# A stacked-layer kernel on one Trainium2 core: one half of the modulation sums goes from the last unit of each layer's first gated stage to the second unit of its second gated stage

## The chip, the cores and the metric

The program runs on one core of one Trainium2 chip. The core has a matrix engine (TensorE, PE in the rows), a vector engine (VectorE, DVE), a scalar engine (ScalarE, ACT), GpSimd (POOL) and a queue engine (SyncE, SP); DMAs are issued from SP, ACT or POOL. The metric is device time of one execution in microseconds. Three runs of the kernel before took 3368.05, 3367.02 and 3374.01 us, median 3368.05 us.

## The reference

A first block (convolution, linear recurrence, attention, mixture of experts) is followed by four layers. What matters here is one layer:

```python
c_act = jax.nn.silu(c)
for i in range(DEPTH_2):                      # 4 layers, D = 1024, SEQ = 256
    mod = (c_act @ ada_w[i] + ada_b[i]).reshape(bsz, N_SUB, 3, d)    # 9 ranges of 1024
    shift, scale, gate = mod[:, :, 0], mod[:, :, 1], mod[:, :, 2]
    h = adaln(x, norm_g[i, 0], shift[:, 0], scale[:, 0])
    x = x + MACARON_W * gate[:, 0, None] * swiglu(h, ffn_w_in[i, 0], ffn_w_out[i, 0])
    h = adaln(x, norm_g[i, 1], shift[:, 1], scale[:, 1])
    ...                                       # a mixer: rwkv, mamba, window attention, rwkv
    x = x + gate[:, 1, None] * y
    h = adaln(x, norm_g[i, 2], shift[:, 2], scale[:, 2])
    x = x + MACARON_W * gate[:, 2, None] * swiglu(h, ffn_w_in[i, 1], ffn_w_out[i, 1])

def swiglu(h, w_in, w_out):
    a, b = jnp.split(h @ w_in, 2, axis=-1)
    return (jax.nn.silu(a) * b) @ w_out
```

The product `c_act @ ada_w[i]` is a vector times a 1024 by 9216 matrix, the modulation sums of this text. Its last 1024 results are the gate of the layer's second gated product, `gate[:, 2]`; nothing else in the layer reads them.

## The kernel before

Each layer has two gated stages (`glu_stage`, keys `ffn00`, `ffn01`, `ffn10` ... `ffn31`: layer, then 0 or 1) with a mixer between them. "First gated stage" is a key that ends in 0, "second" one that ends in 1. A gated stage works through 11 units of 256 hidden columns. For each unit PE makes 64 products of the up projection (L1074 and L1075, into four PSUM banks) and, one unit behind, 48 of the down projection (L1066 to L1068, which add up in four other banks). Weights are float32, and each piece of 128 by 1024 is split into a high part by ACT (L1143) and a low part by DVE (L1250) ahead of the products; three slots hold the split pieces. ACT copies half-sums out of PSUM (L1153, L1160), applies Silu (L1165) and splits the hidden values (L1171); DVE adds the copied halves to the rest (L1256, L1260), multiplies them (L1263) and makes the low half of the split (L1267). Unit 0 and unit 1 are written out, units 2 to 9 are two turns of a loop of four units (`in_turns`, L1036), and unit 10, the last, is written out again. Behind the last unit come the last down products, the scaled residual (L3882), the sums for the next norm (L759), and a barrier between stages (L1010).

Beside this, DVE makes the modulation sums of the layers, which no matrix product touches. The matrix lies in "halves" of 512 results; a half is 2 MB and is loaded as four quarters of 512 KB by four DMAs that ACT issues (`load_half`, L1193) into the same buffers each time. DVE makes each quarter's 128 sums in one pass (`sum_quarter`, L584: a multiply and accumulate over 128 by 1024, and a short read of the accumulator). ACT issues the next half's loads once DVE has finished the half before (`step`). In the loop the sums go by way of `mod_part` (L1291), in the written-out units straight to `mod_sums`. The stage's `pre` waits for all of its sums, adds the bias (L3862) and makes the gain for the next norm (L3863).

A layer has nine ranges of 1024, so 18 halves, numbered 0 to 17. A second gated stage makes halves 0 to 7 of the next layer in its eight loop units. A first gated stage makes the layer's halves 8 to 17: half 8 in unit 1, halves 9 to 16 in the loop, half 17 in unit 10. The layout of the last unit is one line:

```python
            for j in range(n - rest, n):
                unit(j, j, 2 * ranges - 1 if odd and j == n - 1 else None)
```

The order on each engine is the order in which the code is written. DVE and ACT take their instructions one after the other, so that whatever stands behind a sum waits for it. In `unit` of DVE the quarters stand behind `sum_a`: two, then the low part of the down piece (`low_part(j - 1, 5, ...)`), then two more, and after them the next unit's or the tail's `product`. In `unit` of ACT `load_half` stands between `copy_b` and the second high part.

## Time and profile before

| | us |
|---|---|
| median of three runs | 3368.05 |
| the profiled execution, first to last instruction | 3367.9 |
| PE busy | 3090.6 (92%) |
| DVE busy | 2435.7 (72%) |
| ACT busy | 1680.4 (50%) |
| `ffn00` with what leads to it, 680 to 884 us: PE busy of 204 us | 196.75 |
| the second gated stage of layer 0, 1187 to 1388 us: PE busy of 201 us | 195.64 |
| mean granted clock of PE, share of full speed | 0.931 |

The profiled execution lasted 3367.9 us from its first to its last instruction, 0.15 us less than the median of the runs; no longer time is on record for it. Start times below count from its first instruction. The four first gated stages end at about 884, 1588, 2308 and 2856 us, the four second ones at about 1386, 2106, 2655 and 3367 us. A bracket at the end of a row of the timeline gives the time that the engine had sat idle before the instruction and whose instruction ended that. In a row of the windows stand the stretch, its length, the busy time of PE, PEld (PE's weight loads), DVE, ACT and POOL with their counts, then PEclk, the DMA engines' share and GB/s. PEclk is the granted share of PE's clock, 1.00 for 2.4 GHz and 0.50 for 1.2 GHz.

### The profile page before, as it was taken

Reading aid. Unit: us, or ns where it says so; the run is one execution under the profiler, and the core shown is the slowest. Engines: PE = TensorE matmul, PEld = TensorE weight load, DVE = VectorE, ACT = ScalarE, POOL = GpSimd, SP = SyncE. Lnnn points to the kernel's source line nnn. Section 1 sums busy time; section 2 is a strip of 40 time slices with the busy share of each in tenths; the row PEclk is TensorE's granted clock in tenths of the full one; section 3 lists DMA queues with packets and bytes.
Section 4 is the critical chain, followed back from the end, with each engine's and each line's share of the span. In section 5 each row is a group of like instructions: output and inputs, shape, how many; then the busy total and the mean of one; then the engine's idle time right before and its main releaser. Section 6 shows DMA issues by size and latency. Waiting matters only on the chain. (4 is left out here: it accounts for less than half of the span.)

```text
span 3367.9 us, 58567 instructions
## 1 busy us (share of the span) xinstructions
PE 3090.6 (92%) x23849; PEld 2753.4 (82%) x23849; DVE 2435.7 (72%) x3648; ACT 1680.4 (50%) x2444; POOL 134.1 (4%) x152
## 2 busy tenths in 40 slices
PE   7679999899888899999987999999899998988899
PEld 6577777689887789898976899899689898978798
DVE  6669999778765468787577587785668788674555
ACT  4437777654552354544553445544554545442444
POOL 0010000100102000000000000000000000011000
PEclk8779999999999799999986999999899999998899
DMA  9347999767410267586430386774057687300442
GB/s 383 141 175 295 370 369 366 292 244 307 188 69 4 78 253 307 225 312 262 162 128 1 119 312 262 265 307 193 11 225 306 231 310 272 123 2 3 160 183 83
DMA packets 77517, 698.67 MB, mean 207 GB/s; under 512 B 8432, under 2 KB 12528, under 8 KB 55408
## 3 DMA queue, kind: packets, MB, share of 16 engines
q1 hardware_dynamic: 30928, 525.65, 39.7%
q10 hardware_dynamic: 42912, 157.31, 12.3%
q0 software_dynamic: 3456, 12.58, 1.0%
q8 instruction: 161, 2.64, 0.3%
q14 instruction: 60, 0.49, 0.0%
HBM read 691.31 MB, written 4.19 MB: 207 GB/s over the span
## 5 line engine op out<-in xcount | busy, mean ns | idle before, releaser
L1074 PE MATMUL banks<-u_split,w_split 128*128 128x512 f32 x2816 | 1014.9, 403 | 22.9 <-DVE u_split L1319 21.0
L1143 ACT ACTIVATE w_split<-ring 128x1024 fp32r<-128x1024 f32 x513 | 541.3, 1058 | 672.1 <-PE banks L1075 406.5
L1250 DVE TENSOR_TENSOR w_split<-ring,w_split 128x1024 fp32r<-128x1024 f32 x513 | 625.5, 1222 | 293.3 <-ACT w_split L1143 288.7
L1075 PE MATMUL banks<-u_split,w_split 128*128 128x256 f32 x2816 | 797.3, 283 | 0.0
L1074 PEld LDWEIGHTS banks<-u_split,w_split 128*128 128x128 f32 x2816 | 537.3, 191 | 158.8 <-issue 17.9
L1075 PEld LDWEIGHTS banks<-u_split,w_split 128*128 128x128 f32 x2816 | 539.7, 192 | 0.0
L1066 PE MATMUL banks<-h_split,w_split 128*128 128x256 f32 x1408 | 400.6, 285 | 7.9 <-DVE w_split L1250 7.9
L1067 PE MATMUL banks<-h_split,w_split 128*128 128x256 f32 x1408 | 400.5, 284 | 0.0
L1068 PE MATMUL banks<-h_split,w_split 128*128 128x256 f32 x1408 | 400.4, 284 | 0.0
L520 PE MATMUL banks<-bufs_split,ring_split 128*128 128x256 f32 x1376 | 397.0, 289 | 0.0
L584 DVE CUSTOM_DVE_ANT_0 bufs<-bufs 128x1024 f32<-128x1024 f32 x300 | 357.0, 1224 | 12.7 <-DVE w_split L1250 12.7
L518 PE MATMUL banks<-bufs_split 128*128 128x256 f32 x1032 | 305.0, 296 | 47.7 <-DVE ring_split L506 29.3
L2214 DVE TENSOR_TENSOR ring_split<-ring,bufs_split 128x1024 fp32r<-128x1024 f32 x240 | 292.9, 1259 | 19.6 <-ACT bufs_split L2092 19.6
L519 PE MATMUL banks<-bufs_split 128*128 128x256 f32 x984 | 286.7, 291 | 0.0
L1066 PEld LDWEIGHTS banks<-h_split,w_split 128*128 128x128 f32 x1408 | 271.9, 193 | 12.7 <-issue 8.6
L520 PEld LDWEIGHTS banks<-bufs_split,ring_split 128*128 128x128 f32 x1376 | 272.6, 198 | 0.0
L1068 PEld LDWEIGHTS banks<-h_split,w_split 128*128 128x128 f32 x1408 | 272.2, 193 | 0.0
L1067 PEld LDWEIGHTS banks<-h_split,w_split 128*128 128x128 f32 x1408 | 271.9, 193 | 0.0
L2092 ACT ACTIVATE bufs_split<-ring 128x1024 fp32r<-128x1024 f32 x240 | 250.1, 1063 | 32.4 <-PE banks L1958 29.0
L518 PEld LDWEIGHTS banks<-bufs_split 128*128 128x128 f32 x1032 | 206.8, 200 | 58.4 <-DVE ring_split L506 32.3
L506 DVE TENSOR_TENSOR ring_split<-ring,bufs_split 128x1024 fp32r<-128x1024 f32 (+1 forms) x107 | 138.8, 1302 | 132.7 <-ACT bufs_split L495 132.2
L1956 PE MATMUL banks<-bufs_split 128*128 128x512 f32 x480 | 196.0, 408 | 19.7 <-DVE ring_split L2214 19.6
(489 smaller groups left out, 4931.5 us busy)
## 6 DMA issues: line engine op xcount, KB each, us to landing
ring<-stream SPq DMA_DIRECT2D x155, 3072.0 KB, 10.9
bufs<-ada ACTq DMA_DIRECT2D x296, 512.0 KB, 10.4
bufs<-ada POOLq DMA_DIRECT2D x23, 512.0 KB, 6.7
bufs<-ada SPq DMA_DIRECT2D x3, 2048.0 KB, 16.1
ring<-stream SPq DMA_DIRECT2D x2, 2688.0 KB, 10.0
bufs<-c_rows SPq DMA_DIRECT2D x9, 512.0 KB, 4.3
ring<-stream SPq DMA_DIRECT2D x1, 2704.0 KB, 13.1
ring<-stream SPq DMA_DIRECT2D x1, 2176.0 KB, 8.9
```

The costliest lines, as they stand in the source:

```text
L518: pe.matmul(out, w_high, x_high, start=start, stop=False, skip_group_check=True)
L519: pe.matmul(out, w_high, x_low, start=False, stop=False, skip_group_check=True)
L520: return pe.matmul(out, w_low, x_high, start=False, stop=stop, skip_group_check=True)
L584: dve.tensor_tensor_reduce(w, w, c_row, 1.0, 0.0, ALU.mult, ALU.add, into).then_inc(done.sem, 1)
L1066: pe.matmul(out, w(0), x(0), start=start, stop=False, skip_group_check=True)
L1067: pe.matmul(out, w(0), x(1), start=False, stop=False, skip_group_check=True)
L1068: return pe.matmul(out, w(1), x(0), start=False, stop=stop, skip_group_check=True)
L1074: pe.matmul(bank.rearrange("p (a t) -> p a t", a=2), w_high, u_split[:, k, :, :], start=(k == 0), stop=False, skip_group_check=True)
L1075: return pe.matmul(bank[:, 0:SEQ], w_low, u_split[:, k, 0, :], start=False, stop=(k == KC - 1), skip_group_check=True)
L1143: nc.scalar.activation(w_split[:, slot, 0, :], piece(j, b), ACT.Copy).then_inc(high.sem, 1)
L1250: e = nc.vector.tensor_tensor(w_split[:, slot, 1, :], piece(j, b), w_split[:, slot, 0, :].bitcast(F32), ALU.subtract)
L2214: dve.tensor_tensor(low_piece(j, b), piece(j, b), w_high[number % 4].bitcast(F32), ALU.subtract)\
```

## The change

Half 17 of each layer is no longer made in unit 10 of the first gated stage but in unit 1 of the second one, where `odd` is now 1 too. `glu_stage` takes an `ada` of three parts: the half for unit 1 (`carried`), the first half for the loop, and how many the loop makes. In `ffn31`, which made no sums before, this adds one half, and with it the load of `c` (L1059), its Silu (L1211) and the wait for it. The bias of the last four columns of sums moves too, from `adaln_gain` into the second stage's `pre`: one more small DVE instruction there, and 36 columns in place of 40 in the first stage. The other halves keep their units. The changed kernel's lines from the middle of `glu_stage` on have numbers higher by 2, those of `layer_ffn` by up to 7.

```diff
-        layer, range0, ranges = ada or (0, 0, 0)
-        half0 = 2 * (6 + 9 * layer + range0)
+        carried, half1, loop_halves = ada
+        halves = len(carried) + loop_halves
...
-        ada_turns = min(turns, ranges // 2)
+        ada_turns = loop_halves // 4
         rest = n - 2 - 4 * turns
-        odd = ranges % 2
-        assert ranges == 2 * ada_turns + odd and (not odd or rest)
-        column0 = range0 * KC
+        odd = len(carried)
+        assert loop_halves == 4 * ada_turns and ada_turns <= turns and odd <= 1
+        first_half = carried[0] if carried else 0
+        half_of = lambda k: first_half if isinstance(k, int) else k + (half1 - odd)
+        column_of = lambda half: 4 * ((half - 2 * 6) % 18)
...
             for j in range(n - rest, n):
-                unit(j, j, 2 * ranges - 1 if odd and j == n - 1 else None)
+                unit(j, j, None)
...
-            if ranges:
+            if halves:
                 sync.dma_start(c_row, core.c_rows[1:2, :].to_broadcast([P, D])).then_inc(c_loaded.sem, c_loaded.count(16))
...
-                                  core.ada[bass.ds(k + half0, 1), :, q * D:(q + 1) * D].rearrange("a p n -> p (a n)"))\
+                                  core.ada[bass.ds(half_of(k), 1), :, q * D:(q + 1) * D].rearrange("a p n -> p (a n)"))\
...
-                dve.wait_ge(step.sem, step.at(8 * ranges))
+                dve.wait_ge(step.sem, step.at(4 * halves))
...
-        made = (slice(0, EARLY_RANGES * KC), slice(EARLY_RANGES * KC, 9 * KC))[sub]
+        made = (slice(0, EARLY_RANGES * KC), slice(EARLY_RANGES * KC, 9 * KC - 4))[sub]
...
+    here = 2 * (6 + 9 * i)
 
     def pre(dve, link):
+        if s:
+            late = slice(9 * KC - 4, 9 * KC)
+            link(dve.tensor_tensor(core.mod[:, late], core.mod_sums[:, late], core.col(f"ada_b{i}")[:, late], ALU.add))
         link(dve.tensor_scalar(core.half_gate[:], gate, 0.5, None, ALU.mult))
...
-              ada=None if last else (i + 1, 0, EARLY_RANGES) if s else (i, EARLY_RANGES, 9 - EARLY_RANGES), shift=shift, early=early, pre=pre,
+              ada=((here + 17,), 0 if last else here + 18, 0 if last else 2 * EARLY_RANGES) if s else
+              ((here + 2 * EARLY_RANGES,), here + 2 * EARLY_RANGES + 1, 17 - 2 * EARLY_RANGES - 1), shift=shift, early=early, pre=pre,
```

First place: DVE in unit 10, the last unit, of `ffn00`. L584 is a quarter's pass (an `ISA` row with `bufs`) and its accumulator's read (the row that only writes `mod_sums`); L1256 is `sum_a`, L1250 a low part, L1260 and L1263 the product's two steps. Before:

```order
L1256 TENSOR_TENSOR bufs<-banks,bufs 128x512 [waits raw_copied]
L584 ISA bufs,mod_sums<-bufs 128x1024 [waits ada_loaded0]
L584 ISA mod_sums 128x1
L584 ISA bufs,mod_sums<-bufs 128x1024 [waits ada_loaded1]
L584 ISA mod_sums 128x1
L1250 TENSOR_TENSOR w_split<-ring,w_split 128x1024 [waits w_high]
L584 ISA bufs,mod_sums<-bufs 128x1024 [waits w_low,ada_loaded2]
L584 ISA mod_sums 128x1
L584 ISA bufs,mod_sums<-bufs 128x1024 [waits ada_loaded3]
L584 ISA mod_sums 128x1
L1260 TENSOR_TENSOR bufs<-banks,bufs 128x512 [waits evacuated]
L1263 TENSOR_TENSOR bufs<-bufs 128x512 [waits glu_silu,bonus_sums]
```

The same place in the changed kernel:

```order
L1258 TENSOR_TENSOR bufs<-banks,bufs 128x512 [waits raw_copied]
L1252 TENSOR_TENSOR w_split<-ring,w_split 128x1024 [waits w_high]
L1262 TENSOR_TENSOR bufs<-banks,bufs 128x512 [waits w_low,evacuated]
L1265 TENSOR_TENSOR bufs<-bufs 128x512 [waits glu_silu,bonus_sums]
L1269 TENSOR_TENSOR h_split<-bufs,h_split 128x512 [waits h_high]
L1252 TENSOR_TENSOR w_split<-ring,w_split 128x1024 [waits w_high] x2
```

The eight rows of the four quarters are gone, and nothing else moved. The three other first gated stages differ in the same way.

Second place: DVE in unit 1 of `ffn01`; the loop begins at L1036 (L1038). Before:

```order
L1250 TENSOR_TENSOR w_split<-ring,w_split 128x1024 [waits w_high] x3
L1256 TENSOR_TENSOR bufs<-banks,bufs 128x512 [waits raw_copied]
L1250 TENSOR_TENSOR w_split<-ring,w_split 128x1024 [waits w_high]
L1036 UNCONDITIONAL_BRANCH [waits w_low]
L1036 ISA
```

In the changed kernel:

```order
L1252 TENSOR_TENSOR w_split<-ring,w_split 128x1024 [waits w_high] x3
L1258 TENSOR_TENSOR bufs<-banks,bufs 128x512 [waits raw_copied]
L584 ISA bufs,mod_sums<-bufs 128x1024 [waits ada_loaded0]
L584 ISA mod_sums 128x1
L584 ISA bufs,mod_sums<-bufs 128x1024 [waits ada_loaded1]
L584 ISA mod_sums 128x1
L1252 TENSOR_TENSOR w_split<-ring,w_split 128x1024 [waits w_high]
L584 ISA bufs,mod_sums<-bufs 128x1024 [waits w_low,ada_loaded2]
L584 ISA mod_sums 128x1
L584 ISA bufs,mod_sums<-bufs 128x1024 [waits ada_loaded3]
L584 ISA mod_sums 128x1
L1038 UNCONDITIONAL_BRANCH
```

The same eight rows now stand here, as they do in unit 1 of the first gated stages of either kernel. The other second gated stages get them too.

Third place: ACT at the start of unit 1 in `ffn31`. L1165 is the Silu of the hidden values, L1211 that of `c`, L1193 (L1195) the issue of a half's four loads. Before:

```order
L1153 ACTIVATE bufs<-banks 128x512 [waits piece_used]
L1165 ACT_TABLE_LOAD [waits gate_sums]
L1165 ACTIVATE bufs<-bufs 128x512 [waits unit_loaded2]
L1143 ACTIVATE w_split<-ring 128x1024 [waits piece_used]
L1160 ACTIVATE bufs<-banks 128x512 [waits piece_used]
L1143 ACTIVATE w_split<-ring 128x1024 [waits piece_used]
```

In the changed kernel:

```order
L1155 ACTIVATE bufs<-banks 128x512 [waits piece_used]
L1213 ACT_TABLE_LOAD
L1213 ACTIVATE bufs<-bufs 128x1024 [waits c_loaded]
L1167 ACTIVATE bufs<-bufs 128x512 [waits gate_sums,unit_loaded2]
L1145 ACTIVATE w_split<-ring 128x1024 [waits piece_used]
L1162 ACTIVATE bufs<-banks 128x512 [waits piece_used]
L1195 DMA bufs<-ada 128x1024 [waits ada_step]
L1195 DMA bufs<-ada 128x1024 x3
L1145 ACTIVATE w_split<-ring 128x1024 [waits piece_used]
```

The four issues stand between `copy_b` (L1160, L1162) and the second high part; that holds for all four second gated stages. In `ffn31` alone the Silu of `c` is new as well, and the table load no longer waits for `gate_sums`.

## Rows read from the trace of the kernel before

**Rows 1.** The page: its head and the busy row of PE.
```profile
span 3367.9 us, 58567 instructions
...
PE 3090.6 (92%) x23849; PEld 2753.4 (82%) x23849; DVE 2435.7 (72%) x3648; ACT 1680.4 (50%) x2444; POOL 134.1 (4%) x152
```
**Rows 2.** Timeline of PE, `ffn01`, no sums in its last unit: start us, us, engine.
```profile
1369.54 0.28 PE L1066 MATMUL banks<-h_split,w_split 128*128 128x256 f32 x1
...
1381.30 0.27 PE L759 MATMUL banks<-consts_sb,bufs 128*128 128x1 f32 x1
```
**Rows 3.** The same of `ffn00`, with sums in its last unit; idle before in brackets.
```profile
864.08 0.28 PE L1066 MATMUL banks<-h_split,w_split 128*128 128x256 f32 x1
...
871.88 0.36 PE L1066 MATMUL banks<-h_split,w_split 128*128 128x256 f32 x1 [1.89 <-DVE w_split L1250]
...
879.44 0.27 PE L759 MATMUL banks<-consts_sb,bufs 128*128 128x1 f32 x1
```
**Rows 4.** Timeline of DVE in the tails of `ffn00` (first row) and `ffn01`.
```profile
867.45 0.68 DVE L1260 TENSOR_TENSOR bufs<-banks,bufs 128x512 f32<-128x512 f32 x1
...
1370.37 0.69 DVE L1260 TENSOR_TENSOR bufs<-banks,bufs 128x512 f32<-128x512 f32 x1 [1.14 <-ACT bufs L1160]
...
1373.43 2.36 DVE L1250 TENSOR_TENSOR w_split<-ring,w_split 128x1024 fp32r<-128x1024 f32 x2 [0.26 <-ACT w_split L1143]
```
**Rows 5.** Windows in the last down products of `ffn00` and `ffn30`; PEclk after POOL.
```profile
873.00:876.00 3.00, 3.00 (x17) 3.00 (x16) 1.76 (x4) 0.32 (x1) 0.00 (x0) 0.53 0.27 115
2846.00:2849.00 3.00, 3.00 (x27) 3.00 (x26) 2.19 (x5) 0.32 (x1) 0.00 (x0) 1.00 0.03 14
```
**Rows 6.** Timeline of PE, the same places of `ffn10`, `ffn20` and `ffn30`.
```profile
1567.90 0.28 PE L1066 MATMUL banks<-h_split,w_split 128*128 128x256 f32 x1
...
1583.22 0.27 PE L759 MATMUL banks<-consts_sb,bufs 128*128 128x1 f32 x1
...
2287.32 0.28 PE L1066 MATMUL banks<-h_split,w_split 128*128 128x256 f32 x1
...
2303.04 0.27 PE L759 MATMUL banks<-consts_sb,bufs 128*128 128x1 f32 x1
...
2836.52 0.28 PE L1066 MATMUL banks<-h_split,w_split 128*128 128x256 f32 x1
...
2850.37 0.27 PE L759 MATMUL banks<-consts_sb,bufs 128*128 128x1 f32 x1
```
**Rows 7.** Waits of PE over the whole span: us in total, times, longest us.
```profile
PE banks L1066 <- DVE w_split L1250: 7.9, 4, 2.2
```
**Rows 8.** Timeline of ACT and PE in unit 1 of `ffn30`, then PE of `ffn01`.
```profile
2670.27 1.80 ACTq L1193 DMA_DIRECT2D bufs<-ada  x4
...
2672.12 1.06 ACT L1143 ACTIVATE w_split<-ring 128x1024 fp32r<-128x1024 f32 x1 [1.25 <-issue]
...
2674.49 0.50 PE L1074 MATMUL banks<-u_split,w_split 128*128 128x512 f32 x1 [0.24 <-DVE w_split L1250]
...
1204.56 0.47 PE L1074 MATMUL banks<-u_split,w_split 128*128 128x512 f32 x1
```
**Rows 9.** DMA issues: unit 1 of `ffn30`, unit 2 of `ffn11`; KB, us to landing.
```profile
bufs<-ada ACTq DMA_DIRECT2D x4, 512.0 KB, 5.7
...
bufs<-ada ACTq DMA_DIRECT2D x4, 512.0 KB, 12.8
```
**Rows 10.** Timeline of DVE, unit 1 of `ffn30`; window of unit 1 in `ffn01`.
```profile
2680.41 1.21 DVE L584 CUSTOM_DVE_ANT_0 bufs<-bufs 128x1024 f32<-128x1024 f32 x1
...
1208.00:1210.00 2.00, 2.00 (x13) 1.72 (x12) 1.84 (x2) 0.72 (x1) 0.00 (x0) 1.00 0.03 8
```
**Rows 11.** Timeline in unit 1: PE and ACT of `ffn31`, ACT of `ffn30`.
```profile
3185.02 0.47 PE L1074 MATMUL banks<-u_split,w_split 128*128 128x512 f32 x1 [0.41 <-DVE w_split L1250]
...
3180.74 1.28 ACT L1165 ACT_TABLE_LOAD   x1 [1.45 <-DVE bufs L1256]
...
2667.22 1.06 ACT L1211 ACTIVATE bufs<-bufs 128x1024 f32<-128x1024 f32 x1
```
**Rows 12.** Timeline of DVE in `ffn01`, bias and first residual.
```profile
1376.23 0.19 DVE L3862 TENSOR_TENSOR mod<-mod_sums,cols_sb 128x32 f32<-128x32 f32 x1
...
1379.10 3.23 DVE L3882 SCALAR_TENSOR_TENSOR x_sb<-banks,half_gate,x_sb 128x256 f32<-128x256 f32 x8 [1.15 <-PE banks L1068]
```

More of the change, by code:

```diff
@@ L979, in pair_norm_stage, with glu_stage @@
     core.end_stage()
-def glu_stage(core, key, n, src, residual, ada=None, shift=None, early=0, pre=None, then=None, next_key=None, ahead=None):
+def glu_stage(core, key, n, src, residual, ada, shift=None, early=0, pre=None, then=None, next_key=None, ahead=None):
     nc = core.nc
@@ L1208, in _ @@
             copy_a(0, 0)
-            if ranges:
+            if halves:
                 act.wait_ge(c_loaded.sem, c_loaded.at(16))
@@ L1238, in _ @@
             for quarter in ada_loaded:
-                quarter.made += 32 * ranges
+                quarter.made += 16 * halves
         if after:
@@ L1284, in edge_column @@
             def edge_column(k, q):
-                at = column0 + 4 * k + q
+                at = column_of(half_of(k)) + q
                 return core.mod_sums[:, at:at + 1]
@@ L1290, in keep_turn @@
                 dve.wait_ge(step.sem, step.at(turn * 16 + (16 + 4 * odd)))
-                dve.tensor_copy(core.mod_sums[:, bass.ds(turn * 16 + (column0 + 4 * odd), 16)], core.mod_part[:])\
+                dve.tensor_copy(core.mod_sums[:, bass.ds(turn * 16 + column_of(half1), 16)], core.mod_part[:])\
                     .then_inc(kept.sem, 1)
@@ L1337, in _ @@
             sum_a(0, 0)
-            if ranges:
+            if halves:
                 dve.wait_ge(c_ready.sem, c_ready.at(1))
@@ L1390, in _ @@
             h_low.made += n
-            step.made += 8 * ranges
+            step.made += 4 * halves
             core.freed.made += n
```

## The prediction, made before the changed kernel ran

> **What bounds the kernel now.** I read the page first: PE is busy for 3090.6 of 3367.9 us [rows 1]. In the gated stages it is the bound, unit after unit, and work of DVE, ACT or the DMA queues costs nothing there unless PE stops for it. So I looked next for PE's stops at the two places the change touches, the last unit of a first gated stage and the second unit of a second one, in the timeline of PE. The reader is to see a start and an end of the same work in two kinds of stage. From the first down product after the last up product to the first small sum of the next norm (L759) PE has 96 down products to do. In `ffn01`, whose last unit holds no sums, that takes 1381.30 - 1369.54 = 11.76 us without a stop [rows 2]. In `ffn00` it takes 879.44 - 864.08 = 15.36 us, with a stop of 1.89 us before the second 48 [rows 3].
>
> The timeline of DVE says why. The product's first step (L1260) starts 1370.37 - 1369.54 = 0.83 us after PE's down products begin in `ffn01`, and DVE had sat idle before it; in `ffn00` it starts 867.45 - 864.08 = 3.37 us after, straight behind a quarter's sums [rows 4]. It is 2.54 us late. Behind it in the same queue stand the hidden values' split and the low parts of the last two weight pieces, for which PE's second 48 products wait. In `ffn01` the first of these low parts is done at about 1373.43 + 1.18 = 1374.6 us, and PE wants it at half of its 11.7 us, about 1375.4: 0.8 us to spare [rows 2, 4]. 2.54 less 0.8 is 1.7, near the 1.89 seen.
>
> The stop explains only half of the 3.60 us. In the window behind it PE ran at a granted clock of 0.53, so nearly all of it at 1.2 GHz, having stood still for 1.89 us just before [rows 5]; that is the other 1.71 us.
>
> **The change part by part.** Removed, four times: the four quarters of the last unit and their loads. The three other first gated stages take 1583.22 - 1567.90 = 15.32, 2303.04 - 2287.32 = 15.72 and 2850.37 - 2836.52 = 13.85 us for the same work [rows 6]. The view of the waits counts four stops at this line in the whole program, 7.9 us in total and 2.2 the longest, one for each first gated stage [rows 7]. In `ffn30` the clock stayed at 1.00 in the products behind the stop [rows 5], and so it lost less. Against 11.76 us the four lose 3.60 + 3.56 + 3.96 + 2.09 = 13.21 us. Bounds of this gain: at least the stops, 7.9 us, if the clock is lost in any case; at most 4 times the largest, 3.96, so 15.8 us. I take 13.2, since the stages without these sums show the clean 11.76 us with the same instructions. Next late would be the low part with its 0.8 us to spare, which stays in time.
>
> The rest of the tail (residual, squares, sums, barrier) follows PE, and so moves up with it. The two pieces that ACT and DVE prepare for the mixer wait for the last hidden split, not for PE, and move up by 2.5 us or more.
>
> Added, four times: in unit 1 of the second stage ACT issues four loads. Unit 1 of `ffn30` holds such a half in the same place: the issue takes 1.80 us, the high part behind it starts late, and PE stops for 0.24 us; `ffn01` has no stop of note at its start of unit 1 [rows 8]. The four quarters of DVE (1.2 us each) cause no other stop of PE there. I take 0.30 us a stage, the stop and a little for the matmuls behind it; bounds 0.0 and 0.7. The loads must land before DVE comes to them: in `ffn30` the first quarter's pass begins 2680.41 - 2670.27 = 10.14 us after the issue, and such loads landed in 5.7 us [rows 8 to 10], 4.4 us to spare. In a second gated stage the DMA engines are idle at that time (share 0.03) [rows 10].
>
> In `ffn31` the Silu of `c` is new, 1.06 us of ACT. Before it, ACT's table load there waited 1.45 us for DVE and PE stopped for 0.41 us [rows 11]. The load now no longer waits; 1.45 us earlier pays for 1.06 us of Silu, and I set the gain of about 0.3 us against the 0.30 us of the issue: nothing for `ffn31`, bounds -0.4 and +1.1. The wait for `c` itself hides behind the whole of unit 0.
>
> The small bias add in the second stages' `pre` costs about 0.2 us with its semaphore, 0.19 us by its like; DVE has 1.15 us idle ahead of the residual [rows 12], which covers it. If that cover were gone it would cost 0.2 us four times.
>
> Sum: -13.2 + 3 x 0.30 + 0.0 = -12.3 us on the profiled execution's 3367.9 us. The median of the runs is 3368.05, practically the same, and gives **3355.8 us**.
>
> A rule that bears on this: the Trainium skill, TensorE: Matmul & The Clock Gate, section HAM oscillation (how this bites in real kernels), takes only idle gaps longer than these to cost PE its clock. The trace disagrees at 873 to 876 us (0.53) and agrees at 2846 to 2849 us (1.00). By the rule the change would bring back the stops alone, -7.9 + 0.9 = -7.0 us; by the trace, -12.3.
>
> **The rivals.** *Only the stops come back.* The half-speed stretch in `ffn00` may belong to something that stays, and just falls elsewhere. For it: `ffn30` had the same stop without the lost clock. Against it: `ffn01` ran all 96 products at full pace. It gives 3368.05 - 7.9 + 0.9 = 3361.0 us.
>
> *The clock falls otherwise behind the shift.* Each stage start behind a moved tail runs partly at half speed, and where that stretch lies against dense products can change. One stretch more or less is worth about 1.7 us, as in `ffn00`; two of them give 3352.4 or 3359.2 us. The Trainium skill, TensorE: Matmul & The Clock Gate, section What's actually happening, has the gate sampling on its own time and not from the kernel's start, which fits three stages losing 1.7 and one 0.2.
>
> *The gain is eaten before the next stage.* If the end of the stage waited for something other than PE, the last ring transfer or the pieces made ahead for the mixer, the added 0.9 us alone would show: 3369 us. For it: nothing in the rows; against it: the chain residual, sums, barrier hangs on PE.
>
> *Slower: the carried half lands late.* In unit 2 of `ffn11`, next to a ring transfer, loads of a half took 12.8 us instead of 5.7 [rows 9]. If they did so in unit 1 of the second stages, DVE would stand 12.8 - 10.1 = 2.7 us in front of the low parts behind its sums, PE would stop for up to as long, and a stop of this size took 1.7 us of clock with it: 4.4 us in each of four stages, 17.6 in all, so +5.3 us, 3373 us. It decides from 3.1 us a stage, which is 1.4 us of stop, a landing after 11.5 us; from a landing after about 13.2 us the kernel would be slower by over 0.2%. For it: one such time in the trace. Against it: the DMA engines are idle there. The Trainium skill, DMA: Bandwidth & Descriptors, section Issuing engines are not separate DMA queues, says that queues of all engines share the same 16 DMA engines and interleave; the 5.7 and 12.8 us agree, and without a ring transfer beside them the loads should be quick.
>
> **How the numbers follow.** The forecast 0.62, only the stops 0.13, the clock otherwise 0.14, the gain eaten 0.07, the late landing 0.04. The range reaches from below 3352.4 to above 3361.0: 3351 to 3362 us. A measurement of this kernel tells 0.2%, 6.7 us, from no change. Faster by more is the forecast, the clock case and about half of the stops case, whose 7.0 us lie at that bound: 0.82. Within 0.2%: the other half, the eaten gain and a part of the late landing, 0.15. Slower: 0.03.
>
> **What would show it.** After the change: the group at L1068 (L1066 before) without its 7.9 us of idle time; from the first of the last 96 down products to the first small sum 11.8 us in all eight gated stages, at a clock of 1.00; the product's first step within 0.9 us of that start; in unit 1 of the second gated stages a stop of PE of about 0.24 us and loads that land in about 6 us; no table load that waits in `ffn31`. Wrong would make it: a stop of PE that stays at that line, a first stage whose end does not move up by 2 to 4 us, a stop of over 1 us in a second stage's unit 1 or 2, or a mixer that takes longer by what its start has won.

## The result, and the profile of the changed kernel

Four runs of each kernel on one chip: 3353.66 us (3348.29 to 3357.08) against 3367.53 us (3366.09 to 3374.01), a ratio of 0.995 with a 95% interval of 0.9936 to 0.9965. By the ratio the kernel became faster by 16.8 us, somewhere between 12 and 22; the two medians lie 13.9 us apart. Three further sets in the experiments bring the changed kernel to 21 executions, with a mean of 3355.1 us, against 118 of the kernel before with a mean of 3369.5: **14.5 us faster, give or take 1.5**. Single executions scatter much more than the means: 3348 to 3361 us for the one kernel, 3356 to 3377 for the other.

The page of the changed kernel (its profiled execution took 3357.08 us) begins so, with the groups that answer to [rows 1]; the last number of a group is PE's idle time ahead of it:

```profile
span 3355.3 us, 58574 instructions
PE 3087.2 (92%) x23849; PEld 2749.8 (82%) x23849; DVE 2436.8 (73%) x3652; ACT 1681.3 (50%) x2445; POOL 134.3 (4%) x152
L1068 PE MATMUL banks<-h_split,w_split 128*128 128x256 f32 x1408 | 398.3, 283 | 0.0
L1076 PE MATMUL banks<-u_split,w_split 128*128 128x512 f32 x2816 | 1017.4, 404 | 23.7 <-DVE u_split L1321 21.0
```

The idle time at the down products is 0.0. PE made the same 23849 products. The span fell by 12.6 us and PE's busy time by 3.4; it is not the same, since a product at half clock is busy for longer. The tail of `ffn00`, from the first of the last down products to the first small sum, in the timeline of PE:

```profile
869.46 0.28 PE L1068 MATMUL banks<-h_split,w_split 128*128 128x256 f32 x1
881.23 0.27 PE L759 MATMUL banks<-consts_sb,bufs 128*128 128x1 f32 x1
```

That is 11.77 us, against 15.36 in [rows 3], and the six others that end in such a sum show 11.75 to 11.77 too; `ffn31` has no sum behind it, and its 96 products take as long as the others'. DVE behind it (start, duration, what it is; the bracket is its own idle time):

```profile
870.30 0.69 DVE L1262 TENSOR_TENSOR bufs<-banks,bufs 128x512 f32<-128x512 f32 x1 [1.14 <-ACT bufs L1162]
873.36 2.36 DVE L1252 TENSOR_TENSOR w_split<-ring,w_split 128x1024 fp32r<-128x1024 f32 x2 [0.26 <-ACT w_split L1145]
879.02 3.23 DVE L3888 SCALAR_TENSOR_TENSOR x_sb<-banks,half_gate,x_sb 128x256 f32<-128x256 f32 x8 [1.20 <-PE banks L1070]
```

The product's first step starts 0.84 us after the down products, where it started 3.37 us after them [rows 4]; DVE has idle time ahead of it, and the low parts and the residual follow in time. The clock in the products that ran at 0.53 in [rows 5], as windows (the columns are those of [rows 5]):

```profile
873.00:876.00 3.00, 3.00 (x27) 3.00 (x27) 2.51 (x4) 3.00 (x4) 0.00 (x0) 1.00 0.97 418
```

In unit 1 of the second stages the added half shows, here in `ffn01` of the changed kernel: ACT issues four loads, its high part is late, PE stops, and DVE comes to the first quarter 10.18 us after the issue begins.

```profile
1205.45 1.80 ACTq L1195 DMA_DIRECT2D bufs<-ada  x4
1207.30 1.06 ACT L1145 ACTIVATE w_split<-ring 128x1024 fp32r<-128x1024 f32 x1 [1.25 <-issue]
1209.67 0.50 PE L1076 MATMUL banks<-u_split,w_split 128*128 128x512 f32 x1 [0.24 <-DVE w_split L1252]
1215.63 1.22 DVE L584 CUSTOM_DVE_ANT_0 bufs<-bufs 128x1024 f32<-128x1024 f32 x1
```

In the view of DMA issues this stretch has the four loads with 5.6 us to landing (5.9 in `ffn31`):

```profile
bufs<-ada ACTq DMA_DIRECT2D x4, 512.0 KB, 5.6
```

Over the whole program the waits (total, times, longest) of the changed kernel hold one line on the weight pieces:

```profile
PE banks L1076 <- DVE w_split L1252: 2.3, 8, 0.4
```

The kernel before has two: beside the 7.9 us of [rows 7] there is one at the up products. In another profile of it (called before_fourth below) they are:

```profile
PE banks L1066 <- DVE w_split L1250: 7.9, 4, 2.2
PE banks L1074 <- DVE w_split L1250: 1.5, 5, 0.5
```

**Where the first pair of profiles differs.** Cut at the starts and ends of the stages, their 12.6 us are these parts. Everything before the first gated stage is +5.1, the four tails -13.2, units 0 and 1 of the second stages +3.2 and of the first +0.7, the four stretches from a first stage's end to the second's start (mixers) -8.8, and the rest +0.2, with rounding. So only the tails agree with the forecast's terms; two large numbers stand beside them in code that the change left alone. Before the first gated stage the kernels are the same, and yet it starts at 682.03 us in the one and at 687.17 in the other. The first row is of the kernel before, the second of the changed one:

```profile
682.03 0.49 ACT L868 ACTIVATE u_split<-bufs,mod 128x256 fp32r<-128x256 f32 x1
```

```profile
687.17 0.49 ACT L868 ACTIVATE u_split<-bufs,mod 128x256 fp32r<-128x256 f32 x1
```

The windows say what differs there. The stretch of 60 us from 120 us on, before and then changed; the number behind POOL's is the clock:

```profile
120.00:180.00 60.00, 40.72 (x188) 28.91 (x189) 41.02 (x85) 27.34 (x68) 9.26 (x17) 0.70 0.38 137
```

```profile
120.00:180.00 60.00, 40.50 (x167) 27.46 (x168) 41.74 (x85) 27.39 (x67) 9.29 (x17) 0.65 0.33 117
```

PE was busy as long and did 21 products fewer, since it had 0.65 of its clock and not 0.70. The third mixer, 2303.04 to 2457.20 us before and 2297.64 to 2448.14 changed, has the same 922 products in 154.2 and in 150.5 us, again with another clock:

```profile
2303.04:2457.20 154.16, 139.10 (x922) 115.75 (x922) 88.97 (x189) 82.15 (x193) 2.21 (x3) 0.88 0.20 77
```

```profile
2297.64:2448.14 150.50, 135.79 (x922) 113.59 (x922) 89.00 (x189) 82.25 (x192) 2.20 (x3) 0.90 0.21 79
```

The experiments ask three things: whether DVE's order alone makes the stop and its lost clock, what the added half costs, and whether the mixers' 8.8 us belong to the change.

### The profile page after: what moved, and what is told of

Read it like the earlier page. It is cut to its first block and busy times, and to the rows that moved or that the text cites. A ratio compares the mean times of both kernels' runs of the same rounds, so it can differ in the third digit from the quotient of the medians.

```text
span 3355.3 us, 58574 instructions
## 1 busy us (share of the span) xinstructions
PE 3087.2 (92%) x23849; PEld 2749.8 (82%) x23849; DVE 2436.8 (73%) x3652; ACT 1681.3 (50%) x2445; POOL 134.3 (4%) x152
## 3 DMA queue, kind: packets, MB, share of 16 engines
q10 hardware_dynamic: 42912, 157.31, 12.4%
## 5 line engine op out<-in xcount | busy, mean ns | idle before, releaser
L584 DVE CUSTOM_DVE_ANT_0 bufs<-bufs 128x1024 f32<-128x1024 f32 x300 | 357.0, 1225 | 12.0 <-DVE w_split L1252 12.0
```

The source lines that it names most:

```text
L584: dve.tensor_tensor_reduce(w, w, c_row, 1.0, 0.0, ALU.mult, ALU.add, into).then_inc(done.sem, 1)
```

## The experiments

"Tails" is the sum over the four first gated stages from the first of the last down products to the first small sum; "mixers" the sum from those ends to the starts of the second stages; "second units" the sum over the second stages from the first up product to the first down product, which is units 0 and 1. All are read from the one profiled execution of each kernel. The ratio is to the kernel before, on the same chip.

### Each half alone: head_only, tail_only, and both kernels again

head_only, on the changed kernel, makes half 17 in both places, and so has the second stage's part of the change without the first's gain:

```diff
-        carried, half1, loop_halves = ada
-        halves = len(carried) + loop_halves
+        carried, half1, loop_halves, *tail = ada
+        halves = len(carried) + loop_halves + len(tail)
...
-                unit(j, j, None)
+                unit(j, j, 9 if tail and j == n - 1 else None)
...
-              ((here + 2 * EARLY_RANGES,), here + 2 * EARLY_RANGES + 1, 17 - 2 * EARLY_RANGES - 1), shift=shift, early=early, pre=pre,
+              ((here + 2 * EARLY_RANGES,), here + 2 * EARLY_RANGES + 1, 17 - 2 * EARLY_RANGES - 1, here + 17), shift=shift, early=early, pre=pre,
```

> The kernel with both: half 17 is made in the last unit of the first gated stage and once more in the second unit of the second one, so the result is the same and the four added halves stand alone. By the ledger of the prediction this costs 0.9 us over the kernel before (3 x 0.30, nothing in ffn31); by the trace of the changed kernel, which shows second units longer by 0.54, 1.26, 0.65 and 0.79 us, up to 3.2 us. Rival, that the added halves bring the time down by moving the mixers against PE's clock: some us faster than before. The four tails of the first gated stages should keep their stops of about 1.9 us and their 13.9 to 15.7 us from first down product to first small sum.

tail_only makes half 17 nowhere, and its output lacks these sums; the bias add in `pre` stays, with the bias in the place of the sums:

```diff
...
-              ada=((here + 17,), 0 if last else here + 18, 0 if last else 2 * EARLY_RANGES) if s else
+              ada=((), 0 if last else here + 18, 0 if last else 2 * EARLY_RANGES) if s else
```

> Half 17 is made nowhere: the last four columns of each layer's last gate hold the bias alone, that part of the computation is left out. By the ledger the time is before less 13.2 us (all four tails at 11.76 us, no stop, no half-speed stretch in them). If the measured gain of the change, some 14 to 17 us, holds more than the tails and comes from earlier mixers, this kernel should gain as much or more, 15 to 18 us, with the mixers shorter in every execution; if it is drawn anew each time, the mixers of this profile will differ from both others by a few us in either direction.

after_again is the changed kernel, before_again the kernel before, neither with an edit.

> The changed kernel once more, unchanged, for a second profile and a narrower ratio. Theory of the ledger: 12.3 us faster than before, with tails of 11.76 us; what goes beyond differs between the two profiles of this same kernel by several us (first block 687 us in one, maybe 682 in the other; the three mixers behind ffn10, ffn20, ffn30 not all shorter again). Rival, that the change itself shortens the mixers by 8.8 us through the clock: these three stretches are again 322.9, 150.5 and 316.3 us.

> The kernel before once more, for a second profile of it. Ledger: the four tails again 15.3 to 15.7 us or, where the clock does not fall, about 13.9, with stops of 1.9 to 2.3 us; the first block and the mixers differ from the first profile by up to several us. Rival, that the mixers' length is fixed by the program: 325.0, 154.2 and 319.3 us again behind ffn10, ffn20 and ffn30, and a first block of 682 us. The ratio to the kernel before should be 1 within its interval, which tells what an interval is worth.

| | ratio, interval | mean of runs, less before's | tails | mixers | second units |
|---|---|---|---|---|---|
| head_only | 0.9999 (0.9989 to 1.0009) | +0.6 | 59.93 | 1107.3 | 104.90 |
| tail_only | 0.9943 (0.9929 to 0.9956) | -19.7 | 47.03 | 1099.7 | 103.07 |
| after_again | 0.9964 (0.9952 to 0.9977) | -13.7 | 47.02 | 1099.7 | 105.23 |
| before_again | 1.0002 (0.9994 to 1.0011) | +0.3 | 58.81 | 1108.3 | 103.49 |

With half 17 back in the last unit the four stops return, in the waits of head_only:

```profile
PE banks L1068 <- DVE w_split L1252: 7.5, 4, 1.9
```

The whole gain therefore comes from the first stage's part. The added half is not settled by these times: it costs 0.6 us where the stops stay, and 5 to 6 where they are gone, each with some 3 us either way. And the mixers fell into two groups, near 1108 us with the stop and 1100 without it, which looked like a property of the kernels.

### The quarters behind the low parts: two_behind, one_behind

If the stop comes from DVE's order, it goes when DVE makes the last quarters after the last low parts, with every load, sum and issue left where it was. This is the kernel before, with quarters 3 and 4 of the last unit moved:

```diff
+            behind = []
...
-                ada(2)
-                ada(3)
+                for q in (2, 3):
+                    if isinstance(ada_half, int) and j == n - 1 and q >= 2:
+                        behind.append(lambda q=q: ada(q))
+                    else:
+                        ada(q)
...
+            for ada_late in behind:
+                ada_late()
```

> The kernel before with one thing changed: in the last unit of the first gated stages the third and fourth quarter's passes of DVE stand behind the last low parts in place of ahead of the product; all four loads and all sums remain where they were. If the stop comes from DVE's order, the stop of PE is gone with the loads still there, the product starts 0.8 to 0.9 us after the first down product, and the tails take about 11.8 us from down product to first small sum, plus about 1 us since bias, gain and residual now wait for the two passes: 12.8 us, so 10 us faster than before. Rival, that the loads or their issue on ACT in the tail are what hurts: stops and tails stay as before.

one_behind has `q >= 3` there, and so moves the fourth quarter alone.

> The same with only the fourth quarter's pass behind the low parts, so that the product is late by one pass in place of two: 2.54 - 1.15 = 1.4 us, less 0.8 us to spare, a stop of PE of about 0.65 us. If a stop of any size costs the clock with it, the tails take 11.8 + 0.65 + 1.7 = 14.1 us; if a short one costs only itself, 12.4 us, so 4 x 2.7 = 10 us faster than before.

Measured: two_behind 0.9978 (0.9968 to 0.9989), tails 13.03, 13.02, 13.38 and 13.01 us; one_behind 0.9966 (0.9953 to 0.998), tails 13.07, 13.06, 13.43 and 13.06. DVE of two_behind in `ffn00`, and PE's first small sum:

```profile
867.23 2.36 DVE L1250 TENSOR_TENSOR w_split<-ring,w_split 128x1024 fp32r<-128x1024 f32 x2 [0.25 <-ACT w_split L1143]
869.79 1.23 DVE L584 CUSTOM_DVE_ANT_0 bufs<-bufs 128x1024 f32<-128x1024 f32 x1 [0.19 <-DVE w_split L1250]
...
873.99 3.22 DVE L3889 SCALAR_TENSOR_TENSOR x_sb<-banks,half_gate,x_sb 128x256 f32<-128x256 f32 x8
```

```profile
876.16 0.27 PE L759 MATMUL banks<-consts_sb,bufs 128*128 128x1 f32 x1 [1.36 <-POOL bufs L733]
```

The stop is gone with all loads in place, so the loads and ACT's issues have no part in it. But the residual starts 1.3 us late behind the two passes (10.85 us after the first down product, where it started 9.56 us after it in the changed kernel), PE waits 1.36 us at the end, and the tails lose 1.25 to 1.62 us against 11.76 again. Behind the low parts too there is no room for two passes. In one_behind a short stop stays. PE in `ffn00`, and the clock in the products behind it:

```profile
875.87 0.35 PE L1066 MATMUL banks<-h_split,w_split 128*128 128x256 f32 x1 [0.74 <-DVE w_split L1250]
```

```profile
876.50:879.50 3.00, 3.00 (x27) 3.00 (x26) 2.67 (x7) 0.81 (x1) 0.00 (x0) 1.00 0.82 352
```

A stop of 0.74 us cost no clock, 1.00 behind it and so 2.4 GHz; the four took 3.3 us in all, the longest 1.1. The tail of 13.07 us is still longer than the 12.4 that was expected of a stop that costs only itself. One more part is a wait at its end, 0.44 us for the residual behind the one pass that was moved:

```profile
882.28 1.16 PE L759 MATMUL banks<-consts_sb,bufs 128*128 128x1 f32 x9 [0.44 <-POOL bufs L733]
```

By means, two_behind gains 8.2 and one_behind 10.7 us on the kernel before, with 3 to 4 us either way, against 7.2 and 7.0 us that their tails are below 59.6, the average with the stop (worked out below).

### The stop without the half: stop_alone

Was it something of the moved half that gave time back outside the tails? stop_alone is the changed kernel, the half made in the second stages, with four idle passes of DVE in the last unit at the place of the old sums, without loads and issues:

```diff
-                    if ada_half is not None:
+                    if isinstance(j, int) and j == n - 1 and key[-1] == "0":
+                        if q == 0:
+                            dve.wait_ge(step.sem, step.at(4 * halves))
+                        dve.tensor_tensor(ada_slot[:, q * D:(q + 1) * D], c_row, c_row, ALU.max)
+                    elif ada_half is not None:
```

> The changed kernel with four idle passes of DVE (multiply-free, 1024 columns, on data that is not used again) put where the four quarters stood in the last unit of each first gated stage: the stop is back, the loads and their issue on ACT are not. If the order on DVE alone made the stop, each tail again takes 15.3 to 15.7 us, or about 13.9 where the clock stays, and PE stops for 7.5 to 8.5 us in all at that line. If the stop is also what lengthens the mixers, their four stretches come to 1107 to 1109 us with about 270 us at half speed and the kernel takes 19 to 21 us more than the changed one; if the mixers' difference is a matter of single executions, they come to anything between 1099 and 1108 and the kernel takes 12 to 16 us more than the changed one.

Measured: 0.9998 (0.9986 to 1.0011). Its waits, and PE at the start, the stop and the end of the tail of `ffn00`:

```profile
PE banks L1068 <- DVE w_split L1252: 7.2, 4, 1.8
```

```profile
868.55 0.28 PE L1068 MATMUL banks<-h_split,w_split 128*128 128x256 f32 x1
876.27 0.36 PE L1068 MATMUL banks<-h_split,w_split 128*128 128x256 f32 x1 [1.81 <-DVE w_split L1252]
883.83 0.27 PE L759 MATMUL banks<-consts_sb,bufs 128*128 128x1 f32 x1
```

15.28 us, as in the kernel before; the three others take 15.27, 13.77 and 13.78 us, so that two tails lost the clock and two kept it. Passes on DVE alone bring the stop back, without a load and without an issue. Against the changed kernel the tails grew by 11.1 us and the mean by 13.4, give or take 4: within that, the passes bring back the whole time. The mixers took 1101.8 us, though, not 1108. With before_fourth (1099.8) that broke the two groups.

### Only a later mixer: delay_1, delay_2, delay_3

The rival for the mixers was that the whole gain and loss is a matter of when the mixer starts. These are the changed kernel with one, two or three idle passes (3.72 us for three) at the end of each first stage, behind the tail:

```diff
+            if key[-1] == "0":
+                for _ in range(3):
+                    link(dve.tensor_tensor(c_row, c_row, c_row, ALU.max))
```

```profile
884.92 3.72 DVE L1387 TENSOR_TENSOR bufs<-bufs 128x1024 f32<-128x1024 f32 x3
```

> The changed kernel with one idle pass of DVE (about 1.2 us, on data that is not used again) at the very end of each first gated stage, behind the next norm's values and ahead of the barrier, so that the mixer starts later and nothing within the tail changes. Plain ledger: 4 x 1.2 = 4.8 us slower than the changed kernel. Theory that the mixers' share of PE's half speed hangs on when they start: their four stretches, less the added 4.8 us, differ from the 1099.7 us that both profiles of the changed kernel have, and the difference is the clock's (half of the change in time at half speed).

> The same with two passes, 2.4 us each time. Ledger: 9.6 us slower than the changed kernel. By the theory of the start time the mixers' stretches less 9.6 us lie somewhere between 1099.7 and the 1108 us of the kernel before.

> The same with three passes, 3.6 us each time: every mixer starts as late behind its stage's last unit as in the kernel before, with no stop of PE and no half speed in the tail. Ledger: 14.4 us slower than the changed kernel, the four mixer stretches 1099.7 + 14.4 = 1114.1 us. If the later start is what gave the kernel before its 1107.3 to 1108.5 us, these stretches less 14.4 us come to about 1108 and the kernel takes 8 us more than the ledger says; if it was the stop within the tail, they come to 1099.7.

> The changed kernel, a third profile and a ratio on the same chip as the three delays. If the shorter mixers belong to the change, the four stretches are again near 1099.7 us (299 to 303 us of it hidden in no other term) with 250 us or so at half speed; if the two equal sums were chance, anything from 1095 to 1110. The ratio to the kernel before is expected at 0.9955 to 0.9965.

after_third is the changed kernel beside them.

| | ratio, interval | added by the passes | mean, less the changed kernel's 3355.1 |
|---|---|---|---|
| delay_1 | 0.9962 (0.9948 to 0.9976) | 5.0 | +1.3 |
| delay_2 | 0.9977 (0.9966 to 0.9989) | 9.9 | +7.8 |
| delay_3 | 0.9994 (0.9982 to 1.0007) | 14.9 | +13.4 |
| after_third | 0.9956 (0.9941 to 0.997) | 0 | +0.4 |

No delay costs more than its own length: the mixers have no preferred start at which 8 us come or go. In the profiles the mixers, less the passes, take 1096.7, 1097.4 and 1099.8 us, against 1099.7 to 1102.2 in the four profiles of the changed kernel. By the times each delay costs 1.5 to 3.7 us less than its length. The uncertainty is 3 to 4 us, so that the two longer ones are within it and the first is at its edge.

### The loads issued by SP: sync_issue, sync_second

By the rows the added half stops PE through ACT's 1.80 us of issuing ahead of a high part. Here SP issues the loads for unit 1 at the start of each stage, and ACT issues those of the loop alone:

```diff
+            if odd:
+                for q in range(4):
+                    sync.dma_start(ada_slot[:, q * D:(q + 1) * D],
+                                   core.ada[first_half:first_half + 1, :, q * D:(q + 1) * D].rearrange("a p n -> p (a n)"))\
+                        .then_inc(ada_loaded[q].sem, 16)
...
-                if ada_half is not None:
+                if ada_half is not None and not isinstance(ada_half, int):
```

> The changed kernel, with the four loads of each half for the second unit issued by SP at the start of the stage in place of ACT in the second unit. If the stop of 0.24 us in the second unit comes from the issue on ACT, it is gone in all eight gated stages and the kernel is 8 x 0.24 = 2 us faster than the changed kernel, 14 to 15 us faster than the one before, which only the rows can tell for sure. Rival: the ring's loads behind these on SP's queue come late or the second unit's passes on DVE cause the stop, then it stays or moves.

> A third profile of the kernel before, for the spread between executions: by the theory that PE's clock in the sparse stretches is drawn anew each time, first block and mixers differ again by up to several us from both others, and the tails of the first gated stages by up to 1.7 us each; by the rival they repeat to 0.3 us.

> The changed kernel with the four loads of the second unit's half issued by SP at the stage's start, once more, on the same chip as the changed kernel. By the rows of its first profile (no stop of PE in any second unit, the two units 0.8 us shorter in each of eight stages) it is 6 us faster than the changed kernel, 19 to 21 us faster than the kernel before. Rival, that its first ratio of 0.9943 was luck of the clock: 2 us faster than the changed kernel, the eight stops of 2.3 us.

> The changed kernel again, for a comparison with the two others on one chip and a fourth profile. Ratio to the kernel before 0.995 to 0.9965, tails of 11.76 us each. If the shorter mixers belong to the change, their four stretches again take 1099 to 1103 us, 249 to 254 us of it at half speed; if not, the sum leaves that band.

> The kernel before again, for a fourth profile of it and more runs. Ratio 1 within its interval. If the longer mixers belong to it, its four stretches again take 1107 to 1109 us, 265 to 277 us of it at half speed; if not, the sum falls below 1105 us.

before_third and before_fourth are the kernel before, after_fourth the changed kernel, sync_second is sync_issue again.

| | ratio, interval | mean, less before's | tails | mixers | second units |
|---|---|---|---|---|---|
| sync_issue | 0.9943 (0.9926 to 0.996) | -20.1 | 47.02 | 1101.6 | 101.61 |
| sync_second | 0.9938 (0.9925 to 0.9951) | -21.1 | 47.03 | 1099.9 | 101.15 |
| after_fourth | 0.9954 (0.9942 to 0.9967) | -14.4 | 47.05 | 1102.2 | 105.85 |
| before_fourth | 0.9992 (0.9981 to 1.0003) | -2.5 | 60.29 | 1099.8 | 103.41 |
| before_third, one run | no interval | +4.3 | 58.78 | 1107.8 | 103.54 |

Over twelve executions 3349.4 us, 20.2 less than the kernel before and 5.7 less than the changed one: **this version beats both**. In sync_second's timelines SP's issue for `ffn00` and ACT at unit 1 of `ffn01` stand as

```profile
685.61 2.15 SPq L1064 DMA_DIRECT2D bufs<-ada  x4
...
1206.16 1.05 ACT L1150 ACTIVATE w_split<-ring 128x1024 fp32r<-128x1024 f32 x1
```

and in its waits this line is left of the changed kernel's 2.3 us:

```profile
PE banks L1081 <- DVE w_split L1257: 0.4, 2, 0.2
```

SP had been idle and pays 2.15 us for what costs ACT 1.80, but PE does not wait for it. Units 0 and 1 became shorter in all eight stages, the four first from 105.8 to 102.9 us in sum (means of the profiles) and the four second from 105.1 to 101.4: 6.6 us. Of these the stops are 1.9. PE also spent 31 us of these units at half speed in place of 37, by the granted clock of the same profiles, which is worth some 3 us. How far that second part is an effect of the edit is not shown by two profiles. It goes with the order on ACT or with the earlier loads: the edit changed both, and they were not tried apart. The Trainium skill, DMA: Bandwidth & Descriptors, section Issuing engines are not separate DMA queues, says that issuing from several engines saves only the sequencer's time for the issue, which it calls usually small beside the DMA. The trace agrees that the issue is the smaller part, 1.80 us beside the loads' 5.6. But here it stood in the queue on which PE waits, and the whole edit was worth 5.7 us, give or take 3. That all of this is saved issue time is not shown: with the half the second units take 101.4 us here, and without any half, in the kernels that do not make it there, 103.0.

before_fourth has the stops and yet 1099.8 us of mixers. Its third mixer reads as follows, a third profile beside the two windows above:

```profile
2303.36:2453.63 150.27, 134.60 (x922) 112.78 (x922) 89.00 (x189) 82.25 (x193) 2.20 (x3) 0.91 0.20 79
```

So the kernel before has fast mixers too, in some executions, and the 8.8 us of the first pair of profiles can't be booked to the change as they stand. A part of them may belong to it: four profiles of the kernel before average 1106.1 us of mixers and four of the changed one 1100.9.

## Why the prediction was right about the cause, and where it failed

**The stop and its cause: right, and shown.** The reading that quarters of sums ahead of the product in DVE's queue cause PE's stop held in several ways: the group's idle time is 0.0, the product starts 0.84 us after the down products (within 0.9 was forecast), two_behind loses the stop with all loads in place, and stop_alone brings it back without any. The seven tails that end in a small sum last 11.75 to 11.77 us, and all eight ran at full clock, as forecast. The lost clock hangs on the stop too: in the ten profiles whose first gated stages have no stop and no moved pass, all 40 tails take 11.75 or 11.76 us.

**Removed, -13.2: a little too large.** 3.60, 3.56, 3.96 and 2.09 us is what that one execution lost. The five profiles with the stop and half 17 in place (four of the kernel before, head_only) have tails of 60.26, 58.81, 58.78, 60.29 and 59.93 us, on average 59.6, so that the term is -12.6. Of their 20 tails 13 lost the clock and took 15.3 to 15.7 us, 7 kept it and took 13.9; `ffn00`, `ffn10` and `ffn30` did now the one and now the other. The lost clock is 1.5 us each time, 15.36 against 13.86; the 15.7 us of `ffn20` come from a longer stop, 2.25 us in place of 1.88. The step treated a chance of about two in three as a fixed property of three stages.

**Added, three times +0.30: too small.** The stop itself is right (0.24 us at 1209.67), the loads land in 5.6 us (5.7 was taken), and DVE comes to them after 10.18 us (10.14). But over the nine profiles in which ACT issues the half in the second stages (head_only among them), units 0 and 1 there take 104.9 us on average (103.4 to 106.0), over the seven without it 103.0 (102.2 to 103.5): +1.9 us for four stages, give or take 1, where 0.9 was forecast. The step counted the stop and "a little for the matmuls behind it". The sum of PE's stops in these units grew from 0.54 to 0.97 us on average and its time at half speed by 0.6 us, worth 0.3; the rest of the 1.9 is in neither and stays open. The largest part lies in `ffn11`, 26.5 us against 25.7, where the seven profiles without the half agree within 0.25 us.

**`ffn31` at nothing: the wait right, the sum a little low.** By the same averages its units 0 and 1 take 0.4 us longer with the half, within the bounds given. The table load, now ahead of the Silu of `c`, no longer waits. ACT of the changed kernel in `ffn31`, where [rows 11] had 1.45 us of waiting:

```profile
3166.59 1.28 ACT L1213 ACT_TABLE_LOAD   x1
3167.89 1.06 ACT L1213 ACTIVATE bufs<-bufs 128x1024 f32<-128x1024 f32 x1
```

The bias add in the second stages' `pre` cost nothing that any run could tell; it was not tried alone.

**The step that failed: everything outside the two places was put at nothing.** By the profiles' averages the terms come to -12.6 + 1.9 = -10.7 us; the timed difference over all runs is -14.5, and by the ratio of the first four runs it is -16.8. The 3.8 us between -10.7 and -14.5 belong to no term of the sum, and the prediction had them only as a rival, the clock that falls otherwise behind the shift (3.4 us for two stretches). Four profiles of each kernel say where they lie. Their spans differ by 14.1 us: the tails by -12.5, the mixers by -5.2 (1106.1 to 1100.9), the second units by +1.8, the stretch before the first gated stage, the same code in both, by +1.6, and the rest by +0.2.

The clock points the same way. The mean granted clock of the timed runs is 0.9306 for the kernel before and 0.9328 for the changed one. Time at half speed is twice the missing share: 2 x 0.0694 x 3369.5 = 468 us against 2 x 0.0672 x 3355.1 = 451. That is 16 to 17 us less, give or take 5. The tails with the stop hold 8.8 us of it on average, by the windows of the profiles. The other 8 us or so lie outside the tails, and half of them, some 4 us, would be lost time: the size of what is missing.

That this follows the removal of the stops, and by what way, is not shown. The mixers of single profiles of the kernel before range from 1099.8 to 1108.5 us, and some 2 of the 3.8 us are within the uncertainty of the terms and the means. stop_alone, which has the stops back, had mixers of 1101.8 us; two_behind and one_behind, with no stop or a short one, had 1103.6 and 1106.2. Another split fits better. The seven profiles in which the loads of half 17 run in the last unit average 1105.9 us of mixers (1099.8 to 1108.5), the eleven in which they do not, the passes of the delays taken off, 1100.0 (1096.7 to 1102.2). This rival, that the moved loads and not the stops lengthen the mixers, was found in the profiles afterwards and not tried by a run of its own. Against it: two_behind and one_behind keep these loads and still gained 1.0 and 3.7 us more than their tails, though that is within their uncertainty. tail_only leaves the same kind of rest as the changed kernel: 19.7 us timed against 12.6 in its tails.

**The range.** Its low end, 3351 us, stood under the two-stretch case by 1.4 us and left no room for what an execution does by itself. The first four runs' ratio puts the changed kernel at 3367.5 x 0.995 = 3350.7 us (interval 3346 to 3356), just below that end; the 21 runs put it at 3355.1. That this is near the forecast's 3355.8 is in part luck: the removed term was 0.6 us too large, the added one 1.0 too small, the missing 3.8 us went the other way, and the median that the sum started from, 3368.05 us, lay 1.5 below the mean of all runs. The range left no room because every term was read from one execution, as if its clock were a property of the code, and the two executions' first 680 us, which are the same code, differ by 5.1 us.

**The other rivals.** Only the stops come back (3361.0): refuted by the tails, which are at full clock everywhere. The Trainium skill, TensorE: Matmul & The Clock Gate, section HAM oscillation (how this bites in real kernels), takes only longer idle gaps than these to cost the clock. The runs disagree, since a stretch at half speed followed stops of 1.9 to 2.2 us in 13 of 20 tails, and they agree for the 0.74 us of one_behind. The gain eaten before the next stage: refuted, the stages' ends moved up. The carried half landing late: refuted, 5.6 and 5.9 us.

**Left open.** Whether the 3.8 us are a lasting effect of the change, of its moved loads or of its stops, and what the added half costs: 5.5 us, give or take 3.3, by the times (means of tail_only and of the changed kernel), 0.6 by those of head_only, and 1.9 in the units. A set of runs with the granted clock recorded stage by stage in each of them would tell; one profile for each set can't.

## What to carry to other kernels

Work that nothing waits for still has a place in a queue: put it where the engine's next instruction has slack, not ahead of the last product of a stage, and price its DMA issues as instructions of the queue in which they stand. A short stop of the busiest engine is to be priced with the clock it may lose, as a chance and not as a constant, from several profiles. Before a difference in an untouched stretch is explained, profile each kernel again, and compare averages: here two groups that had held through seven profiles overlapped with the next ones, and what is left of their difference is 5 us in place of 8.8.

## What the runs showed of the hardware

PE's clock after a stop: 0.74 us left it at 1.00; stops of 1.9 to 2.2 us were followed by half speed (0.53 in a window of [rows 5]) in 13 of 20 tails of the same code, for 1.5 us of lost time each; stops of 1.8 us (stop_alone) in 2 of 4. None of the 40 tails without a stop lost it. From one execution to the next the same 680 us of code differed by up to 6 us and the same mixers by up to 8.7, each time with another granted clock (0.70 and 0.65, 0.88 and 0.91 in windows above). Four loads of 512 KB cost their issuing engine 1.80 us on ACT and 2.15 us on SP. Moving them from ACT to an earlier place on SP was worth 5.7 us, of which PE's stops are 1.9.
